# Extra row buffers for gathered expert rows, in a two-layer mixer with product-key experts, and a new order of early loads

**Profile.** How to read it: one execution, slowest core, us unless ns; L and a number is a source line. 1 busy time by engine, 2 the same in 40 slices (tenths; PEclk the granted TensorE clock), 3 DMA queues, 4 the chain that set the end, 5 groups by cost and what they waited for, 6 DMA issues and landing times.

```text
span 2825.3 us, 35653 instructions
## 1 busy us (share of the span) xinstructions
PE 2132.6 (75%) x10889; PEld 934.6 (33%) x10889; DVE 1787.7 (63%) x4251; ACT 708.3 (25%) x1840; POOL 1713.7 (61%) x1611
## 2 busy tenths in 40 slices
PE   5997788877877866666665897988787776667665
PEld 2565454333333432322211453324432221212120
DVE  3343777866787577888874456543676757565662
ACT  1111122422533122322221111522242212221111
POOL 1001666656766667677767777661367677777674
PEclk8998899777878876867665899769788666677665
DMA  8664999999999999999999999999699999999897
GB/s 303 225 251 148 383 384 363 349 358 373 375 333 328 398 368 372 362 383 367 365 362 364 366 396 390 340 352 358 229 349 371 396 365 373 379 386 366 329 362 260
DMA packets 322307, 980.63 MB, mean 347 GB/s; under 512 B 29224, under 2 KB 109146, under 8 KB 315590
## 3 DMA queue, kind: packets, MB, share of 16 engines
q0 software_dynamic: 228096, 855.74, 80.2%
q1 hardware_dynamic: 94022, 122.60, 12.8%
HBM read 975.80 MB, written 2.42 MB: 346 GB/s over the span
## 4 chain that ended last, share of the span: by engine, by line
PE 31%; issue 20%; DVE 18%; DMA 16%; POOL 10%; another core or an unknown queue 2%; ACT 1%; DVEq 0%; POOLq 0%; SPq 0%; ACTq 0%
PE bank L1183 11%; DMA t_rows<-peer_v,t_idx 9%; DMA t_rows<-peer_u,t_idx 5%; DVE t_rows L1844 5%; POOL t_rows L1417 5%; POOL t_rows L1427 5%; PE bank L970 4%; PE bank L1153 4%; PE bank L1040 2%; PE bank L1125 2%; PE bank L937 2%; PE bank L1098 1%; PE bank L890 1%; PE bank L981 1%
## 5 line engine op out<-in xcount | busy, mean ns | idle before, releaser
L1183 PE MATMUL bank<-t_rows,t_diag 64*64 64x512 f32 x6144 | 1131.7, 806 | 493.3 <-DMA t_rows<-peer_v,t_idx 313.7
L1844 DVE SCALAR_TENSOR_TENSOR t_rows<-t_rows,t_area_y 128x1024 f32<-128x1024 f32 x768 | 941.8, 1226 | 399.0 <-DMA t_rows<-peer_u,t_idx 316.7
L1427 POOL DMA_INDIRECT t_rows<-peer_v,t_idx x768 | 847.3, 1103 | 428.7 <-issue 210.1
L1417 POOL DMA_INDIRECT t_rows<-peer_u,t_idx x768 | 821.3, 1069 | 363.5 <-issue 215.5
L1183 PEld LDWEIGHTS bank<-t_rows,t_diag 64*64 64x64 f32 x6144 | 217.7, 162 | 1140.0 <-DMA t_rows<-peer_v,t_idx 678.5
L1358 ACT ACTIVATE t_diag<-t_ident,t_wgt 128x64 f32<-128x64 f32 x768 | 244.6, 339 | 687.6 <-PE bank L1183 233.4
L1153 PE MATMUL bank<-t_h2T,t_ring 128*128 128x128 f32 (+1 forms) x1280 | 229.3, 338 | 14.8 <-issue 14.3
L1153 PEld LDWEIGHTS bank<-t_h2T,t_ring 128*128 128x128 f32 x1280 | 199.5, 223 | 95.5 <-issue 87.8
L970 PE MATMUL bank<-t_hT,t_ring 128*128 128x256 f32 (+1 forms) x816 | 188.4, 386 | 13.7 <-DMA t_ring<-w_in 8.2
L970 PEld LDWEIGHTS bank<-t_hT,t_ring 128*128 128x128 f32 x816 | 152.2, 200 | 66.6 <-issue 44.2
L1371 POOL DMA_DIRECT2D t_rows<-w_mod x48 | 25.8, 540 | 222.5 <-PE bank L937 208.9
(11 more groups left out here) (278 smaller groups left out, 1786.7 us busy)
## 6 DMA issues: line engine op xcount, KB each, us to landing
t_rows<-w_mod POOLq DMA_DIRECT2D x48, 1024.0 KB, 8.2
t_ring<-peer_wq SPq DMA_DIRECT2D x40, 1024.0 KB
t_ring<-w_in SPq DMA_DIRECT2D x33, 1024.0 KB
t_ring<-w_out SPq DMA_DIRECT2D x20, 1024.0 KB
t_rows<-peer_u,t_idx POOLq DMA_INDIRECT x768
t_rows<-peer_v,t_idx POOLq DMA_INDIRECT x768
t_room_m<-mod_scr SPq DMA_DIRECT2D x18, 512.0 KB
t_gate<-mod_scr SPq DMA_DIRECT2D x6, 512.0 KB
```

The source lines that it names most:

```text
L1183: last = nc.tensor.matmul(sum_bank[r][64 * c:64 * c + 64, :], diag[tok, n % DIAGS, :], v_rows[n % V_ROWS][tok, c * 512:(c + 1) * 512], sta ...
L1417: pool.indirect_dma_start(u_rows[n % U_ROWS], None, A["peer_u"], bass.IndirectOffsetOnAxis(idx[:, t, h, j:j + 1], 0)) \
L1427: pool.indirect_dma_start(v_rows[n % V_ROWS], None, A["peer_v"], bass.IndirectOffsetOnAxis(idx[:, t, h, j:j + 1], 0)) \
L1844: done(V.scalar_tensor_tensor(out=u_rows[n % U_ROWS], in0=u_rows[n % U_ROWS], scalar=1.0, in1=area_y[:, t, :], op0=ALU.mult, op1=ALU.mult, ...
```

**Starting point.**

| | before |
|---|---|
| time, median of 3 runs | 2840.83 us (2836.14 to 2854.9) |
| profiled execution: time / span | 2827.11 us / 2825.3 us |
| PE (TensorE) busy | 2132.6 us, 75% |
| DVE (VectorE) busy | 1787.7 us, 63% |
| POOL (GpSimd) busy | 1713.7 us, 61% |
| ACT (ScalarE) busy | 708.3 us, 25% |
| indirect gathers and slabs (queue 0) | 855.74 MB |
| other DMA (queue 1) | 122.60 MB |
| mean DMA rate | 347 GB/s |

**Computes.**

```python
def peer_ffn(h, wq, keys, u, v):            # one chunk of tokens
    q = (xc @ wq).reshape(TOKEN_CHUNK, PEER_HEADS, 2, half)
    s = jnp.einsum('thpd,hpkd->thpk', q, keys)
    s_top, i_top = lax.top_k(s, PEER_TOPK)
    ...                                     # cand_s: 16 x 16 sums of the two halves
    best_s, best_j = lax.top_k(cand_s, PEER_TOPK)
    idx = jnp.take_along_axis(cand_i, best_j, axis=-1)
    gate = jax.nn.softmax(best_s, axis=-1)
    act = jax.nn.gelu(jnp.einsum('thkd,td->thk', u[idx], xc), approximate=False)
    return jnp.einsum('thk,thkd->td', gate * act, v[idx])

for li in range(DEPTH):
    mod = split(c_act @ w_mod[li] + b_mod[li])          # six rows of 1024
    h = modulate(rmsnorm(x, norm1_g[li]), mod[0], mod[1])
    y, yc = token_mixer(h, hc, lp, ...)
    x = x + mod[2] * y
    h2 = modulate(rmsnorm(x, norm2_g[li]), mod[3], mod[4])
    x = x + mod[5] * peer_ffn(h2, ...)
```

**Change tried.** The spectrum's room becomes two more `u` buffers for items 58 to 419 and from item 470 on, and the room of the context queries becomes one more `v` buffer from item 190 on. The buffer of an item is the one that was used longest ago among those that are open. The attention's score matmuls stand three maps ahead in place of two. Empty instructions (`nop`) in front of the gathers and in the top-16 searches are gone. The row `gate5` is loaded only when it differs from the last one. The early loads (`w_mod` slabs, first weights, filter) come in another order, and some units are placed elsewhere.

```diff
-AHEAD = 2
+AHEAD = 3
-DOT_AT, GELU_AT, W_AT, V_AT, DIAG_AT, MM_AT, SUM_AT, ADD_AT, DRAIN = 4, 5, 6, 8, 11, 12, 13, 15, 17
+DOT_AT, GELU_AT, W_AT, V_AT, DIAG_AT, MM_AT, SUM_AT, ADD_AT, DRAIN = 4, 5, 6, 8, 10, 12, 13, 15, 17
...
+SPEC_U = [(58, 3 * TILE_ITEMS + 36), (3 * TILE_ITEMS + 86, 6 * TILE_ITEMS)]
+QUERY_V = [(TILE_ITEMS + 62, 6 * TILE_ITEMS)]
+
+def rotation(rows, extra):
+    last, uses, out = {}, {}, []
+    for n in range(6 * TILE_ITEMS):
+        open_rows = list(range(rows)) + [rows + k for k, parts in enumerate(extra) if any(lo <= n < hi for lo, hi in parts)]
+        row = min(open_rows, key=lambda r: (last.get(r, -1), r))
+        uses[row] = uses.get(row, 0) + 1
+        out.append((row, last.get(row, -1), uses[row]))
+        last[row] = n
+    return out
+
+U_PLACE = rotation(U_ROWS, [SPEC_U, SPEC_U])
+V_PLACE = rotation(V_ROWS, [QUERY_V])
...
+def new_gate5(q):
+    return q == 0 or (QUEUE[q][0], QUEUE[q][1] // 2) != (QUEUE[q - 1][0], QUEUE[q - 1][1] // 2)
...
     out = [("s", l, t, n) for n in range(AHEAD)]
     waiting = None
     for n in range(MAPS):
+        if n >= WA_HEADS and not has_pv(l, t, n):
+            out.append(("cb", l, t, n + 1))
         if n + AHEAD < MAPS:
             out.append(("s", l, t, n + AHEAD))
         if n == WA_HEADS - 1 and not in_two(l, t):
             out.append(("sk", l, t))
-        if n >= WA_HEADS and not has_pv(l, t, n):
-            out.append(("cb", l, t, n + 1))
...
-    share = [n * k // 28 for k in (0, 6, 10, 18, 24, 28)] if MODS_BETWEEN else [0, 6, 10, 18, 26, 34]
-    out += woven(hy[0:6], f0[2] + f0[3], mods[0:share[1]]) + [("lm",)]
+    share = [n * k // 28 for k in (0, 4, 10, 18, 24, 28)] if MODS_BETWEEN else [0, 6, 10, 18, 26, 34]
+    out += hy[0:2] + woven(hy[2:6], f0[2] + f0[3], mods[0:share[1]]) + [("lm",)]
...
-    return out + fin[0:1] + lat[6:] + woven(fin[1:3], mods[share[5]:]) + fin[3:] + hd
+    return out + fin[0:1] + lat[6:] + [("V", 0, LAT, 1)] + woven(fin[1:3], mods[share[5]:]) + fin[3:] + hd
...
-    out += [(2 * T, ("ldc",))]
+    out += [(3 * T + 44, ("ldc",))]
...
+        u_rows += [spec_flat[:, 0:D], spec_flat[:, D:2 * D]]
+        v_rows.append(qT[:, 1, :, :].rearrange("p b t -> p (b t)")[:, 0:D])
...
-            sp.wait_ge(mod_used, 5)
+            sp.wait_ge(mod_used, 3)
             load_weights(0)
+            sp.wait_ge(mod_used, 6)
             for dst, src in filter_list:
                 sp.dma_start(dst, src).then_inc(filter_in, 16)
-            sp.wait_ge(mod_used, 7)
             for n in range(1, W_SLOTS):
                 load_weights(n)
...
                 if kind == "mk":
                     n = SLABS[u] - 1
+                    if n < KD <= n + MOD_SLOTS:
+                        return
...
+                elif kind == "fd" and u[1] == 0:
+                    pool.wait_ge(mod_used, KD)
+                    pool.wait_ge(filter_in, FILTER)
+                    for n in range(KD, KD + MOD_SLOTS):
+                        load_slab(n)
...
-                    if n >= U_ROWS:
-                        pool.wait_ge(dot_done, n - U_ROWS + 1)
-                    stand_alone(pool)
-                    pool.indirect_dma_start(u_rows[n % U_ROWS], None, A["peer_u"],
+                    row, prior, _ = U_PLACE[n]
+                    wait_some(pool, dot_done, prior + 1)
+                    for m, (first, _) in enumerate(SPEC_U):
+                        if n == first:
+                            pool.wait_ge(y_hy, HYENA["iv", m, LAT, 1])
+                    pool.indirect_dma_start(u_rows[row], None, A["peer_u"],
                                             bass.IndirectOffsetOnAxis(idx[:, t, h, j:j + 1], 0)) \
-                        .then_inc(u_in[n % U_ROWS], 16)
+                        .then_inc(u_in[row], 16)
...
-                    if n >= V_ROWS:
-                        pool.wait_ge(v_used, n - V_ROWS + 1)
-                    stand_alone(pool)
-                    pool.indirect_dma_start(v_rows[n % V_ROWS], None, A["peer_v"],
+                    row, prior, _ = V_PLACE[n]
+                    wait_some(pool, v_used, prior + 1)
+                    if n == QUERY_V[0][0]:
+                        wait_group(pool, ("s", 0, 3, MAPS - 1))
+                    pool.indirect_dma_start(v_rows[row], None, A["peer_v"],
...
-                    stand_alone(dve)
                     done(V.max(top_s[:, a, 0:8], src))
-                    stand_alone(dve)
                     done(V.max_index(top_i[:, a, 0:8], top_s[:, a, 0:8], src))
```

More of the change, by code:

```diff
@@ L110, in pt_slot, with gate5_load @@
     return n if n < WA_HEADS or in_two(l, t) else WA_HEADS + (n - WA_HEADS) // 2
+def gate5_load(q):
+    return sum(1 for n in range(q + 1) if new_gate5(n))
+def new_gate5(q):
+    return q == 0 or (QUEUE[q][0], QUEUE[q][1] // 2) != (QUEUE[q - 1][0], QUEUE[q - 1][1] // 2)
 def key_range(l, t):
@@ L293, in first_segment @@
     mix, fin = sum(mix_units(0, 0), []), finish_units(0, 0)
-    out += timed(0, (qkv_units(0, LAT), 4, 28), (hy[0:6], 28, 40),
-                 (hy[6:12], 40.5, 43), (hy[12:14], 45.2, 46.8), (hy[14:15], 49, 49), (hy[15:17], 51.5, 53),
-                 (hy[17:18], 55.5, 55.5), (at[:-2], 57.5, 92), (at[-2:-1], 92.5, 92.5),
+    out += timed(0, ([u for u in qkv_units(0, LAT) if u != ("V", 0, LAT, 1)], 4, 26), (hy[0:6], 26.5, 38.5),
+                 (hy[6:12], 39, 41.5), (hy[12:14], 43.7, 45.3), (hy[14:15], 47.5, 47.5), (hy[15:17], 50, 51.5),
+                 (hy[17:18], 54, 54), (at[:-2], 56, 92), (at[-2:-1], 92.5, 92.5),
                  (row_units(0, (0,)), 95.1, 95.1), (at[-1:], 95, 95), (mix, 96.5, 106.5), (fin[0:1], 107.5, 107.5),
@@ L304, in first_segment @@
                  (o[26:], 101, 103), (hd[0:2], 105.5, 108.5), (hd[2:3], 111, 111), (hd[3:], 113.2, 125))
-    out += [(q * T + ADD_AT + 1.5, ("ldg", q)) for q in range(1, 4)]
-    out += [(2 * T, ("ldc",))]
+    out += [(q * T + ADD_AT + 1.5, ("ldg", q)) for q in range(1, 4) if new_gate5(q)]
+    out += [(3 * T + 44, ("ldc",))]
     n2, n0 = norm_units(1, (2,)), norm_units(1, LAT)
@@ L339, in second_segment @@
     out += [(5 * T + ADD_AT + 0.5, ("ldf",))]
-    out += [(5 * T + ADD_AT + 0.7, ("ldg", 5))]
     out += timed(5 * T, ([("z1", 0)], ADD_AT + 1, ADD_AT + 1), ([("z2", 0)], ADD_AT + 4, ADD_AT + 4),
@@ L520, in build @@
         v_rows = [rows[:, (U_ROWS + n) * D:(U_ROWS + n + 1) * D] for n in range(V_ROWS)]
+        spec_flat = spec[:, :, :].rearrange("p k c -> p (k c)")
+        u_rows += [spec_flat[:, 0:D], spec_flat[:, D:2 * D]]
+        v_rows.append(qT[:, 1, :, :].rearrange("p b t -> p (b t)")[:, 0:D])
         mod_slab = [rows[:, n * 2048:(n + 1) * 2048] for n in range(MOD_SLOTS)]
@@ L652, in build @@
         top_ready = sem("top_ready")
-        u_in = [sem(f"u_in{n}") for n in range(U_ROWS)]
-        v_in = [sem(f"v_in{n}") for n in range(V_ROWS)]
+        u_in = [sem(f"u_in{n}") for n in range(U_ROWS + 2)]
+        v_in = [sem(f"v_in{n}") for n in range(V_ROWS + 1)]
         dot_done = sem("dot_done")
@@ L696, in wait_spec_out @@
                 eng.wait_ge(spec_out[n], 48 - 16 * n)
-        def stand_alone(eng):
-            eng.nop(nofuse=True)
         def at(u):
@@ L840, in unit @@
                     sp.wait_ge(y_hy, 2)
+                    sp.wait_ge(dot_done, SPEC_U[0][1])
                     wait_spec_out(sp)
@@ L974, in unit @@
                     _, l, ts, j = u
+                    once(("hT", l, ts), [("hT", l, ts, g) for g in range(2 * len(ts))])
                     w = weights(u)
@@ L1177, in tick @@
                             pe.wait_ge(x_added, X_READY[QUEUE[q]])
-                    pe.wait_ge(v_in[n % V_ROWS], 16 * (n // V_ROWS + 1))
+                    row, _, use = V_PLACE[n]
+                    pe.wait_ge(v_in[row], 16 * use)
                     pe.wait_ge(diag_ready, n + 1)
@@ L1183, in tick @@
                             last = nc.tensor.matmul(sum_bank[r][64 * c:64 * c + 64, :], diag[tok, n % DIAGS, :],
-                                                    v_rows[n % V_ROWS][tok, c * 512:(c + 1) * 512],
+                                                    v_rows[row][tok, c * 512:(c + 1) * 512],
                                                     start=k == 0, stop=k == TILE_ITEMS - 1)
@@ L1423, in tick @@
                     h, j = n // TOPK % HEADS, n % TOPK
-                    if n >= V_ROWS:
-                        pool.wait_ge(v_used, n - V_ROWS + 1)
-                    stand_alone(pool)
-                    pool.indirect_dma_start(v_rows[n % V_ROWS], None, A["peer_v"],
+                    row, prior, _ = V_PLACE[n]
[3 more added lines that the diff above has]
+                    pool.indirect_dma_start(v_rows[row], None, A["peer_v"],
                                             bass.IndirectOffsetOnAxis(idx[:, t, h, j:j + 1], 0)) \
-                        .then_inc(v_in[n % V_ROWS], 16)
+                        .then_inc(v_in[row], 16)
             pool.wait_ge(first_in, FIRST)
@@ L1842, in tick @@
```

(7 more changed lines are left out.)

**Effect.** Faster: a run takes 2.8% less time than it did.

| | before | changed |
|---|---|---|
| time, median of 10 runs | 2842.04 us (2828.37 to 2867.74) | 2766.29 us (2757.07 to 2776.32) |
| ratio, 95% interval | | 0.972 (0.9689 to 0.975) |
| profiled execution, span | 2825.3 us | 2766.2 us |
| first gather of an expert row | 274.9 us | 267.3 us |
| 385th `u` gather (item 384, the first of the fourth tile) | 1504.1 us | 1459.7 us |

The change brought 2.8%, some 80 us by the ratio; 76 us lie between the medians. The forecast was 30 us. The last three lines of the table are of one execution each.

A forecast was written before the change was run, and what follows sets the result against it. The prediction took the DMA engines to bound the segments, with time left to win where their queue runs short. Savings of 17, 8, 3 and 2 us made 30 us, 1.1%, giving 2811 us, range 2780 to 2840 us.

The forecast's parts named there:

- The empty instructions sit on engines that mostly wait: In front of gathers and in top-16 searches: removing these instructions saves 2 us, in the first head of each segment.
- the DMA engines bound the segments: In stretches with little attention, DMA share 0.99 at 372 GB/s: more buffers can only lengthen the queue there.
- The extra buffers and the scores three maps ahead: Beside attention, about 500 us of the segments: rate from 346 to 372 GB/s gives 35 us, half taken, 17 us.
- The earlier weights: At the start: first weights, which held the chain for 19.87 us, are asked for two slabs earlier, saving 8 us.
- The two loads of `gate5` that are saved: Two loads of this row less are 1 MB, worth 3 us at 372 GB/s.
- The other side: Weight loads land later behind deeper gather queues, TensorE slips, first gather is delayed: 2865 us; chance 0.07 for slower by over 1%.

**Why the prediction was wrong.**

**The main cause of the measured outcome.** The time fell by 2.8% mostly because the empty instructions ahead of the gathers and inside the top-16 searches went. With all of them put back into the changed kernel the ratio to the kernel before rose from 0.972 to 0.9885, 47 us of some 80. With them taken out of the kernel before and nothing else changed, it took 2792.67 us instead of 2830.22 us on the same chip, ratio 0.9856 (0.9829 to 0.9883), or 41 us.

**The step that failed: "The empty instructions sit on engines that mostly wait; in the first head of each segment they are worth 2 us."** The forecast priced them only where a segment waits for its first search, and took everything else as hidden. They are worth 41 to 47 us. It is when an engine waits that they cost. In the kernel before the wait for a buffer stood on the empty instruction and not on the gather (no gather carried a wait; in the changed kernel 1524 of 1536 did). After its buffer was released, a gather for a `u` row started 773 ns later with an empty instruction ahead of it and 270 ns later without (medians, in every kernel that had or lacked them), while two gathers in a row stood 0.30 us apart either way. And each step of a search waits for the step before it, so a search took 12.24 us in place of 10.74 us where it was measured whole, with some 60 us over all 48 searches, in which VectorE could not do the products behind them. Taken out of the kernel before, those ahead of the gathers bring 13 us and those in the searches 23 us; put back into the changed kernel, 21 and 15 us. Which is the larger stays open.

The Trainium skill ("Perfetto Trace Analysis", section "Per-engine timelines") says that an instruction of the sequencer alone is waited for in the sequencer, which is ready to decode the next only afterwards, whereas a gather issued by GpSimd is pushed into a wait queue and waits there, decoded. The trace agrees in that 0.5 us are lost only behind a wait, and in that 0.52 us pass from the end of one empty instruction to that of the next with just one gather between them. That this half microsecond is the decoding is argued, not shown.

**The premise that failed: that the DMA engines bound the segments, so that in a full stretch nothing is left to win.** A stretch at a share of 0.99 and 372 GB/s was taken for full. The kernel before itself has stretches with more:

```profile
1640.00:1740.00 100.00, 84.02 (x472) 45.08 (x469) 60.99 (x117) 13.76 (x50) 74.66 (x66) 0.97 1.03 399
...
2150.00:2250.00 100.00, 72.77 (x356) 26.52 (x356) 66.17 (x155) 20.50 (x59) 68.54 (x63) 0.74 1.03 397
```

(Start and end, length, busy times of PE, PEld, DVE, ACT and POOL, granted clock, DMA share, GB/s.) With the empty instructions gone and the bytes unchanged, the kernel before moved 386 GB/s from 2250 to 2350 us in place of 372. And the packets show only two to three gathers in flight on average, some 3 to 4 us of transfer. A share near 1 says that the engines held a packet, not that a long queue stood behind it. So a delay of GpSimd by half a microsecond, or of VectorE by 1.5 us, could still reach the DMA engines. For the gathers' part a count agrees: waits between two gathers that ended with fewer than 1.5 gathers in flight fell from 59 to 31 when both kinds were taken out of the kernel before, and were 47 in place of 32 and 36 when those ahead of the gathers were put back into the changed kernel. With those in the searches put back they were 30, so how that part reaches the end is argued, not shown.

**What was right, and what stays open.** All terms but the empty instructions came to 28 us in the forecast. Measured, everything else in the change is worth 33 us (what is left of the gain with the empty instructions put back) to 39 us (the changed kernel against the kernel before without them). So that part of the sum was about right. Its split is less sure. The extra buffers and the scores three maps ahead were put at 17 us together; with the buffers taken away alone the changed kernel lost 14 us, with two maps ahead alone 11 us, neither of them clear of its uncertainty, and the two were not taken away together. The earlier weights were put at 8 us, and the first gather came 7.6 us earlier; but 1.5 us of that is the shorter search in front of it, and over all traces it started between 268.6 and 274.9 us with the old order of loads and between 264.4 and 273.2 us with the new one. No run changed the order of the loads alone. The two loads of `gate5` that are saved are there (queue 1 moves 121.55 MB, 122.60 MB before); their 3 us were not measured apart, nor were the diagonal that is built one item earlier and the units that moved.

**The other side.** The forecast's way to a slower kernel was that weights for TensorE arrive later behind deeper gather queues and that the first gather starts later. The first gather did not, and the new buffers did not make the kernel slower. From the 385th to the 481st `u` gather, where no search runs and the spectrum's room is closed for 50 items, the changed kernel took 304.1 us and the kernel before 295.2 us; a second execution of the changed kernel took 298.5 us, so some 6 of these 9 us are no more than the difference between two executions.

**The sum as it should have been:** 41 to 47 us for the empty instructions and 33 to 39 us for everything else, some 80 us in all. The forecast had 2 and 28 us.

**What to carry to other kernels.**

An instruction that does nothing but wait is not free: look at the time from the releasing instruction's end to the start of the one that waited, and put the wait on the instruction that needs it. Count such an instruction by how often the engine stands at a wait, and by what chain it lengthens, not by the engine's busy share, in which it never shows. And before calling a stretch bound by DMA, count the transfers in flight: a share of 0.99 with two or three transfers under way can still leave time that a quicker issue wins.

**What the runs showed of the hardware.**

- An empty instruction ahead of a GpSimd gather, carrying the gather's wait, added 0.50 us to its start after a wait (773 against 270 ns) and nothing when there was nothing to wait for (0.30 us between two gathers in both kernels).
- An empty instruction between two steps of VectorE's search added little each: 0.10 us stood between MAX8's or FIND_INDEX8's end and the next step's start with it and 0.03 to 0.04 us without, but 0.46 us after the first step of a search that had stood behind a wait of 8.23 us. It was 1.5 us over that search and some 60 us over 48 searches.
- GpSimd can start a gather of 128 rows every 1.25 us (0.95 us and a gap of 0.30 us), which is 2.5 us for an item; 32 items in a row took 2.7 to 3.5 us each in the kernel before. An item's two transfers take 2.8 us at 372 GB/s, so issue and transfer are close to each other.
- The kernel before with and without its empty instructions differed by 1.4% in time, with the busy times of VectorE and GpSimd within 0.2% of each other.
